# A seventh weight slot in the room of the padded keys and values, half-array score tiles in one run, and what the plan makes of both

## The chip, the cores and the metric

The program runs on the eight cores of one Trainium2 chip, each with its own share of the rows and without exchange between them. The time is the device time of the slowest core, in microseconds. Times before, in three runs: 2335.66, 2335.61 and 2332.11 us, median 2335.61 us.

## What is computed

Four layers over two prompts of 4096 frames and eight samples of 16 frames, width 2048. Cut to what matters here:

```
h = rms_norm(x, norm_g);  z = h @ w_in          # split among three head groups
# A: GLU, causal depthwise conv (31), layer norm, swish, w_pw, SiLU gate
# B: 16 query heads x 64, 2 KV heads, window of 128 frames in 64-frame chunks
s = einsum('...ikgd,...jkd->...kgij', q, k) * SWA_SCALE + bias
m = max(max(s), sink);  p = exp(s - m)
w = p / (sum(p) + exp(sink - m))
o = einsum('...kgij,...jkd->...ikgd', w, v)     # times a SiLU gate
# C: 4 heads x 128 over 256 memory tokens, SiLU gate
x = x + concat([A, B, C]) @ w_out               # a final rms_norm after the last layer
```

The keys and values of B are 64 wide for each of the two KV heads, so both heads together fill the 128 partitions.

## The kernel before

Each core holds up to 1536 prompt frames (1024 of its own and the halo of the window, which shrinks by 128 frames a layer) and 16 sample frames, channels on partitions. A layer projects h in units: one unit is 128 output channels, a weight block of 128x2048 in bf16 (512 KB), multiplied in three (at the start six) column tiles of 16 matmuls each. The weight blocks go through a ring of `NSLOT` = 6 buffers, loaded by the POOL queue (L1192); block n waits until the last matmul of block n-6 is done, and until those DMA transposes have landed that the plan puts before it.

All five instruction streams come from one plan. `chart()` lists every step with its engine, an estimated cost, a rank and what it waits for, and `Chart.run()` simulates them into one fixed order for PE (TensorE), ACT, DVE, POOL and SP, and deals out the eight PSUM banks. `BANKS_HELD` says how many banks a class of steps may hold at a time. At run time each engine goes through its list in that order and waits on semaphores.

The steps of the attention group B (PE lines L1519 to L1562), per item, an item being one 64-frame chunk of a layer; there are 22+20+18+16 = 76 prompt items and four sample items:

- `("S", l, c, j)`, j = 0 to 3: one score tile, 128x384 in one PSUM bank. Its 128 rows are two heads of 64 queries. The keys stand twice, `kz0` with the lower 64 partitions filled and `kz1` with the upper 64, the rest zero, so that a matmul over all 128 partitions gives one KV head: one of 192 columns (L1533), and for the other head one of 64 (L1536) and one of 128 (L1537). Chunks 8 and 9 get a mask row added (L1535, L1539).
- DVE adds the bias and takes the maximum (L2018), ACT the exponentials (L1749), DVE the sums and the normalising (D1, D2), SP a DMA transpose (L1333).
- `("AV", l, c)`: three matmuls of 512 columns (L1560 to L1562), `VZ0` and `VZ1` being the values of one head with zeros in the other's columns.

Around it lie the other PE steps: `p` (L1473), `mkv` (L1488, L1492), `CV` (the convolution, L1600), `Sp` (L1612: the sums of the layer norm over 128 partitions in groups, with the 128x8 matrix `onesblk`, two matmuls in each of 64 steps), `PW` (L1625), `o` (L1650 to L1654), `rs` (L1664). At the start, while the blocks of x come in and are normalised (`nb`: ACT L1681, PE L1454, DVE L1879), PE works off the units in `EARLY` (12 to 16), each tile as soon as its part of x is there. At the end the last layer's norm (`hs`) scales three quarters of each group on DVE (L2161) and one quarter on POOL (L1284), and SP stores it (L1421).

## Time and profile before

| | us |
|---|---|
| median of the runs shown | 2335.61 |
| the profiled execution, its own time | 2334.25 |
| its span, core 2, the slowest | 2332.4 |
| spans of the eight cores | 2303.6 to 2332.4 |
| PE busy | 2190.0 (94%) |
| DVE busy | 1344.9 (58%) |
| ACT busy | 986.7 (42%) |
| POOL busy | 391.9 (17%) |

The time of an execution is the slowest core's span and some 2 us around it. Matmuls overlap: the time of a matmul in a row of the timeline goes on while the next one has begun, so what a matmul costs on PE is read from the starts of it and of the next, not from its duration. In a timeline row the first number is the start, the second the time from the first instruction's start to the last one's end, and in brackets stands how long the engine was idle ahead of it and what ended that.

### The profile page before, as it was taken

Reading aid. Unit: us, or ns where it says so; the run is one execution under the profiler, and the core shown is the slowest. Engines: PE = TensorE matmul, PEld = TensorE weight load, DVE = VectorE, ACT = ScalarE, POOL = GpSimd, SP = SyncE. Lnnn points to the kernel's source line nnn. Section 1 sums busy time; section 2 is a strip of 40 time slices with the busy share of each in tenths; the row PEclk is TensorE's granted clock in tenths of the full one; section 3 lists DMA queues with packets and bytes.
Section 4 is the critical chain, followed back from the end, with each engine's and each line's share of the span. In section 5 each row is a group of like instructions: output and inputs, shape, how many; then the busy total and the mean of one; then the engine's idle time right before and its main releaser. Section 6 shows DMA issues by size and latency. Waiting matters only on the chain.

```text
span 2332.4 us, 46665 instructions; the slowest of 8 cores (2303.6 to 2332.4 us)
## 1 busy us (share of the span) xinstructions
PE 2190.0 (94%) x14880; PEld 1295.8 (56%) x15004; DVE 1344.9 (58%) x4027; ACT 986.7 (42%) x2889; POOL 391.9 (17%) x486
## 2 busy tenths in 40 slices
PE   5899999999999999999999999999999999789996
PEld 4555545445545655555555565555555666456564
DVE  5625897843362359886336147876445247656545
ACT  4425555423341355563334145454334246344333
POOL 0110232000002104310000302420000211421003
PEclk9999999999999999999999999999999999899998
DMA  9576687637876767794787776887487686786575
GB/s 239 127 124 111 114 147 121 121 69 177 205 165 114 128 117 125 134 150 92 146 211 174 125 130 115 137 137 137 94 214 187 121 146 125 123 102 133 124 151 170
DMA packets 346286, 325.42 MB, mean 140 GB/s; under 512 B 234368, under 2 KB 294208, under 8 KB 343488
## 3 DMA queue, kind: packets, MB, share of 16 engines
q0 software_dynamic: 42080, 141.63, 38.6%
q1 hardware_dynamic: 303968, 180.82, 32.7%
q8 instruction: 125, 2.05, 0.4%
q14 instruction: 113, 0.93, 0.2%
HBM read 356.11 MB, written 61.81 MB: 179 GB/s over the span
## 4 chain that ended last, share of the span: by engine, by line
PE 74%; DVE 10%; issue 6%; DMA 5%; ACT 3%; SPq 1%; DVEq 0%; POOL 0%; ACTq 0%; POOLq 0%
PE ps L1473 44%; PE ps L1651 10%; PE ps L1654 10%; DMA ring<-w_in_r 2%; DVE hx L1879 2%; PE ps L1600 1%; DMA gy<-xb 1%; PE ps L1492 1%; PE ps L1488 1%; DMA za<-cd 1%; DVE za L2119 1%; PE ps L1533 1%; PE ps L1625 1%; DVE hx L2158 1%; DVE hx L2042 1%
## 5 line engine op out<-in xcount | busy, mean ns | idle before, releaser
L1473 PE MATMUL ps<-hx,ring 128*128 128x464 bf16 (+11 forms) x7451 | 1357.6, 335 | 30.1 <-DVE hx L1879 10.6
L1473 PEld LDWEIGHTS ps<-hx,ring 128*128 128x128 bf16 x7536 | 711.4, 99 | 548.7 <-issue 43.6
L1651 PE MATMUL ps<-gy,ring 128*128 128x448 bf16 (+4 forms) x1536 | 306.5, 334 | 0.0
L1749 ACT ACTIVATE hx<-ps,negm 128x192 bf16<-128x192 f32 x608 | 248.6, 427 | 109.6 <-DVE negm L2018 97.5
L1654 PE MATMUL ps<-gy,ring 128*128 128x512 bf16 (+6 forms) x1497 | 290.7, 336 | 2.9 <-DVE gy L2133 0.9
L2018 DVE CUSTOM_DVE_ANT_0 ps<-ps,biasP_s,der 128x192 f32<-128x192 f32 x608 | 219.7, 419 | 107.4 <-PE ps L1537 85.9
L1651 PEld LDWEIGHTS ps<-gy,ring 128*128 128x128 bf16 x1536 | 147.9, 97 | 118.1 <-issue 0.7
L1654 PEld LDWEIGHTS ps<-gy,ring 128*128 128x128 bf16 x1536 | 147.6, 98 | 117.9 <-issue 3.8
L1192 POOL DMA_DIRECT2D ring<-w_in_r x152 | 82.5, 546 | 758.4 <-PE ps L1473 274.5
L1821 ACT ACTIVATE hx<-za,par 128x448 bf16<-128x448 f32 (+4 forms) x144 | 94.1, 654 | 268.5 <-DVE za L2141 268.5
L2150 DVE TENSOR_TENSOR za<-za 128x448 f32<-128x448 f32 (+6 forms) x180 | 106.6, 592 | 171.4 <-ACT za L1832 169.4
L1726 ACT ACTIVATE th<-ps 128x512 f32<-128x512 f32 (+6 forms) x192 | 98.1, 512 | 234.7 <-PE ps L1473 188.7
L2141 DVE TENSOR_TENSOR za<-ps,za 128x512 f32<-128x512 f32 (+6 forms) x192 | 112.0, 583 | 116.9 <-PE ps L1651 116.8
L1230 POOL TENSOR_TENSOR za<-maskJ_s,wc 128x1280 bf16<-128x1280 bf16 x64 | 150.2, 2348 | 119.9 <-PE ps L1600 100.8
L1942 DVE SCALAR_TENSOR_TENSOR gt<-th,ps 128x448 bf16<-128x448 f32 (+6 forms) x144 | 83.3, 578 | 109.2 <-ACT th L1726 108.7
L1710 ACT ACTIVATE gy<-ps 128x448 bf16<-128x448 f32 (+6 forms) x105 | 50.2, 478 | 223.2 <-PE ps L1473 223.0
L2042 DVE TENSOR_SCALAR hx<-hx,rec 128x192 bf16<-128x192 bf16 (+1 forms) x616 | 135.6, 293 | 9.5 <-DVE rec L2036 0.9
L1749 ACT ACTIVATION_READ_ACCUMULATOR hx<-ps,negm 128x1 f32 x608 | 129.1, 212 | 0.0
L1192 POOL DMA_DIRECT2D ring<-w_out_r x64 | 33.8, 528 | 492.4 <-PE ps L1651 328.2
L1778 ACT ACTIVATE zb<-ps,mneg 128x256 bf16<-128x256 f32 (+1 forms) x168 | 77.7, 473 | 58.8 <-DVE mneg L2051 58.2
L1832 ACT ACTIVATE za<-za 128x448 f32<-128x448 f32 (+6 forms) x180 | 95.2, 529 | 4.9 <-DVE za L2150 4.8
L2018 DVE DVE_READ_ACCUMULATOR2_ANT negm<- 128x1 f32 x616 | 85.6, 139 | 0.0
(176 smaller groups left out, 2309.9 us busy)
## 6 DMA issues: line engine op xcount, KB each, us to landing
ring<-w_in_r POOLq DMA_DIRECT2D x152, 512.0 KB, 8.7
ring<-w_out_r POOLq DMA_DIRECT2D x64, 512.0 KB, 7.4
ring<-w_mkv_r POOLq DMA_DIRECT2D x32, 512.0 KB, 9.6
xscr<-za SPq DMA_DIRECT2D x48, 256.0 KB, 3.3
xscr<-za SPq DMA_DIRECT2D x48, 232.0 KB, 7.2
za<-xb SPq DMA_DIRECT2D x8, 1024.0 KB, 13.7
za<-xscr SPq DMA_DIRECT2D x32, 256.0 KB, 6.1
za<-xscr SPq DMA_DIRECT2D x32, 232.0 KB, 5.8
```

The source lines that it names most:

```text
L1192: g.dma_start(out=ring[n % NSLOT][:], in_=src).then_inc(w_land[n % NSLOT], 16)
L1230: g.tensor_tensor(out=toe[gp % 2], in0=maskJ[:].rearrange("p (j h) -> p j h", j=16).unsqueeze(1).to_broadcast([128, 10, 16, 8]), in1=w.uns ...
L1473: mm_ = pe.matmul(ps[:, 0:n], lhsT=wt[:, 128 * k:128 * k + 128], rhs=hT[:, k, t0:t0 + n], start=k == 0, stop=k == KC - 1)
L1651: mm_ = pe.matmul(ps[:, 0:nm], lhsT=w, rhs=y, start=False, stop=q == 3 and k == 3)
L1654: mm_ = pe.matmul(ps[:, 0:n], lhsT=w, rhs=y, start=q == 0 and k == 0, stop=False)
L1726: ac.activation(out=t[:, 0:n], in_=ps[:, 0:n], func=AF.Tanh, scale=0.5).then_inc(th_set, 1)
L1749: x = ac.activation(out=P[b][:, o:o + 192], in_=ps[:, 192 * kv:192 + 192 * kv], func=AF.Exp, bias=negm[b][:, q:q + 1], scale=-1.0, accum_o ...
L1832: ac.activation(out=sqt[r % 2][:, 0:n], in_=x[:, 0:n], func=AF.Square).then_inc(xo_sq, 1)
L2018: x = dv.tensor_tensor_reduce(out=sc, in0=sc, in1=b, scale=-1.0, scalar=der[l % 2][:, o + q:o + q + 1], op0=ALU.add, op1=ALU.min, accum_ou ...
L2042: x = dv.tensor_scalar(out=p, in0=p, scalar1=rec[a % 2][:, q:q + 1], scalar2=None, op0=ALU.mult)
L2141: dv.tensor_tensor(out=x[:, 0:n], in0=ps[:, 0:n], in1=x[:, 0:n], op=ALU.add).then_inc(ps_done(ev), 1)
L2150: dv.tensor_tensor(out=acc[:, a0:a0 + n], in0=acc[:, a0:a0 + n], in1=sqt[r % 2][:, 0:n], op=ALU.add).then_inc(acc_add, 1)
```

## The change

What it does:

1. Keys: one `kz` in place of `kz0` and `kz1`, with no zeros. A score matmul now takes 64 partitions, `rows = slice(64*kv, 64*kv+64)`, of queries and keys. Values: one `VV` in place of `VZ0` and `VZ1`; the first two matmuls of an AV step write 64 partitions of the output each, from 64 columns of `VV`. The third (`VB`) stays as it is. The same for the sample (`kzs`, `VZs`). The copies into them are one where there were two, seven of eight zero fills at the start go, and two of seven small loads a layer.
2. The room that this frees in `hx` holds a seventh ring buffer, `NSLOT = 7`. `EARLY` takes in unit 17.
3. The four score tiles of an item are multiplied in one run: PE waits for four free banks, then issues all twelve matmuls, x from 0 to 3, the two KV heads in turn. A bank now holds the scores of one KV head for two x, where it held both heads of one x. DVE and ACT go through them in the new order. A sample's scores take two banks, one a head. `BANKS_HELD["score"]` is 4.
4. `onesblk` becomes 128x128, so an Sp matmul has 128 output rows, of which the first 8 are read as before.
5. The final scaling is all on DVE, four quarters in one instruction, with another rank; POOL's part goes.
6. The mask constant doubles, since the sum that brings it in now runs over 64 partitions.
7. The plan's costs change (`S_ITEM`, AV, the copies), and with them, with the banks and with the seventh slot, the order of all five engines.

```diff
-NSLOT = 6
+NSLOT = 7
-MASKED = -480000.0
+MASKED = -960000.0
...
-    onesblk = (p_[:, None] % 8 == np.arange(8)[None, :]).astype(np.float32) / 512
+    onesblk = (p_[:, None] % 8 == np.arange(128)[None, :] % 8).astype(np.float32) / 512
...
-EARLY = range(12, 17)
+EARLY = range(12, 18)
...
-BANKS_HELD = {"main": 5, "score": 3, "conv": 2, "side": 2}
+S_ITEM = 0.54
+BANKS_HELD = {"main": 5, "score": 4, "conv": 2, "side": 2}
...
-                took = mm(384) + 0.01
-                if ch in (8, 9):
-                    took += 0.11
+                took = 0.01 if j < nj - 1 else S_ITEM if nj == 4 else 0.3
+                if ch in (8, 9) and j == 3:
+                    took += 0.22
...
-            add(PE, ("AV", l, ch), mm(512, 3) if nj == 4 else mm(128, 4), (1, a), ...
+            add(PE, ("AV", l, ch), mm(512, 2) + 0.13 if nj == 4 else mm(128, 2) + 0.13, (1, a), ...
...
-                    elif 1 < n < NSLOT:
-                        e.wait_ge(x_land[n - 1], 16)
+                    elif 1 < n < NSLOT:
+                        e.wait_ge(x_land[(n - 1) % 5], 16 * ((n - 1) // 5 + 1))
...
+                    begin(ev)
+                    last = 1 if c == "s" else 3
+                    if j < last:
+                        continue
+                    part = [("S", l, c, h) for h in range(last + 1)]
...
-                    pe.matmul(ps[:, 0:192], lhsT=q, rhs=kz0[:, ka:kb + 64], start=True, stop=clear)
...
-                    pe.matmul(ps[:, 192:256], lhsT=q, rhs=kz1[:, kb:kb + 64], start=True, stop=True)
-                    mm_ = pe.matmul(ps[:, 256:384], lhsT=q, rhs=kz1[:, ka:kb], start=True, stop=clear)
...
+                    for x in range(4):
+                        for kv in range(2):
+                            own = part[x - x % 2 + kv]
+                            ps, rows = psb[bank[own][0]], slice(64 * kv, 64 * kv + 64)
+                            q = gB[rows, x, c - 2].rearrange("p h q -> p (h q)")
+                            o = 192 * (x % 2)
+                            if kv == 0:
+                                mm_ = pe.matmul(ps[:, o:o + 192], lhsT=q, rhs=kz[rows, ka:kb + 64], start=True, stop=clear)
+                            else:
+                                pe.matmul(ps[:, o:o + 64], lhsT=q, rhs=kz[rows, kb:kb + 64], start=True, stop=True)
+                                o += 64
+                                mm_ = pe.matmul(ps[:, o:o + 128], lhsT=q, rhs=kz[rows, ka:kb], start=True, stop=clear)
...
-                        pe.matmul(ps[:, :], lhsT=VZ0[:, (rc - 2) % 8, :], rhs=pv[:, 0], start=True, stop=False)
-                        pe.matmul(ps[:, :], lhsT=VZ1[:, (rc - 2) % 8, :], rhs=pv[:, 2], start=False, stop=False)
+                        pe.matmul(ps[0:64, :], lhsT=VV[:, (rc - 2) % 8, 0:64], rhs=pv[:, 0], start=True, stop=False)
+                        pe.matmul(ps[64:128, :], lhsT=VV[:, (rc - 2) % 8, 64:128], rhs=pv[:, 2], start=True, stop=False)
...
-                        mm_ = pe.matmul(ps[0:8, 0:2 * n], lhsT=onesblk[:], rhs=sqc_of(l)[:, :, gg, :],
+                        mm_ = pe.matmul(ps[:, 0:2 * n], lhsT=onesblk[:], rhs=sqc_of(l)[:, :, gg, :],
...
-                    add(DVE, ("hs", l, i, g), on_dve(3 * w), (0.5, i, g), aft)
-                    add(POOL, ("hs", l, i, g), 0.2 + 0.0029 * w, (0, i, g), ...
+                    add(DVE, ("hs", l, i, g), on_dve(4 * w), (1, 5, i, g), aft)
```

Where it moves instructions, first on PE in layer 0, at the first items of the attention. L1533 to L1537 (L1535 to L1539 after the change) are score matmuls, `ps` and a number the PSUM bank; the other rows are projections. Before:

```order
L1492 MATMUL ps6<-ring1,za 128x128 x32
L1533 MATMUL ps3<-hx,gy 128x192
L1536 MATMUL ps3<-hx,gy 128x64
L1537 MATMUL ps3<-hx,gy 128x128
L1473 MATMUL ps4<-hx,ring2 128x448 x4
L1533 MATMUL ps1<-hx,gy 128x192
L1536 MATMUL ps1<-hx,gy 128x64
L1537 MATMUL ps1<-hx,gy 128x128
L1473 MATMUL ps4<-hx,ring2 128x448 x12
```

And with the change, the first item there:

```order
L1484 MATMUL ps1<-hx,za 128x128 x32
L1465 MATMUL ps7<-hx,ring0 128x448 x4
L1535 MATMUL ps0<-hx,gy 128x192
L1537 MATMUL ps4<-hx,gy 128x64
L1539 MATMUL ps4<-hx,gy 128x128
L1535 MATMUL ps0<-hx,gy 128x192
L1537 MATMUL ps4<-hx,gy 128x64
L1539 MATMUL ps4<-hx,gy 128x128
L1535 MATMUL ps5<-hx,gy 128x192
L1537 MATMUL ps6<-hx,gy 128x64
L1539 MATMUL ps6<-hx,gy 128x128
```

Tiles stood singly or in small groups among the projections; now the twelve matmuls of an item stand together over four banks, the two heads in turn on different banks.

Second, PE at the start, in the last part of the incoming x. L1454 (L1446) is the norm of a block of x, L1473 (L1465) a projection, 16 matmuls to a tile. Before:

```order
L1473 MATMUL ps7<-hx,ring3 128x256 x16
L1473 MATMUL ps5<-hx,ring4 128x256 x4
L1454 MATMUL ps2<-zb,onesD 128x128 x16
L1473 MATMUL ps5<-hx,ring4 128x256 x12
L1473 MATMUL ps6<-hx,ring0 128x464 x16
```

And with the change:

```order
L1465 MATMUL ps1<-hx,ring4 128x256 x12
L1446 MATMUL ps0<-zb,onesD 128x128 x16
L1465 MATMUL ps1<-hx,ring4 128x256 x4
L1465 MATMUL ps5<-hx,ring5 128x256 x16
L1465 MATMUL ps6<-hx,ring0 128x464 x12
```

Five of the six tiles of the unit in buffer 5 (unit 17, 960 of its 1424 columns) now stand ahead of the first 464-column tile; before, all of it stood behind the five tiles of 464 columns.

Third, DVE at the very end. L2141 (L2144) takes an output tile out of PSUM, L2150 (L2153) adds up squares for the last norm, L2161 (L2164) is the final scaling. Before:

```order
L2161 TENSOR_TENSOR hx<-hx,za 128x3x384
L2141 TENSOR_TENSOR za<-ps,za 128x208
L2161 TENSOR_TENSOR hx<-hx,za 128x3x384
L2150 TENSOR_TENSOR za<-za 128x208 x4
L2161 TENSOR_TENSOR hx<-hx,za 128x3x208 x4
```

And with the change:

```order
L2164 TENSOR_TENSOR hx<-hx,za 128x4x384
L2144 TENSOR_TENSOR za<-ps,za 128x208
L2153 TENSOR_TENSOR za<-za 128x208
L2164 TENSOR_TENSOR hx<-hx,za 128x4x384
L2153 TENSOR_TENSOR za<-za 128x208
L2164 TENSOR_TENSOR hx<-hx,za 128x4x384
L2164 TENSOR_TENSOR hx<-hx,za 128x4x208 x4
```

The sums of squares no longer wait behind all the scalings of the middle tile.

## Rows read from the trace of the kernel before

**Rows 1.** The page: busy times, and the chain that ended last by engine.
```profile
PE 2190.0 (94%) x14880; PEld 1295.8 (56%) x15004; DVE 1344.9 (58%) x4027; ACT 986.7 (42%) x2889; POOL 391.9 (17%) x486
...
PE 74%; DVE 10%; issue 6%; DMA 5%; ACT 3%; SPq 1%; DVEq 0%; POOL 0%; ACTq 0%; POOLq 0%
```

**Rows 2.** Spans and mean granted clock of two cores of the first die.
```profile
core 1: 2303.6 us, clock 0.987
core 2: 2332.4 us, clock 0.983
```

**Rows 3.** Core 2 by stretch: length, busy times, granted clock, DMA share, GB/s.
```profile
240.00:360.00 120.00, 111.92 (x745) 62.25 (x752) 103.26 (x339) 62.56 (x246) 39.63 (x36) 0.99 0.75 131
...
1990.00:2070.00 80.00, 63.42 (x511) 40.47 (x509) 50.81 (x189) 34.89 (x136) 34.31 (x34) 0.89 0.71 116
```

**Rows 4.** Waits of PE on core 2: us in total, times, longest.
```profile
PE ps L1533 <- DVE cst L2081: 10.5, 2, 9.9
PE ps L1473 <- DMA ring<-w_in_r: 9.4, 4, 6.1
...
PE ps L1533 <- ACT hx L1749: 0.6, 1, 0.6
```

**Rows 5.** Timeline of PE on core 2: two AV matmuls, then a score tile.
```profile
251.76 0.38 PE L1560 MATMUL ps<-hx 128*128 128x512 bf16 x1
251.97 0.38 PE L1561 MATMUL ps<-hx 128*128 128x512 bf16 x1
...
256.92 0.25 PE L1533 MATMUL ps<-hx,gy 128*128 128x192 bf16 x1
257.00 0.19 PE L1536 MATMUL ps<-hx,gy 128*128 128x64 bf16 x1
257.03 0.22 PE L1537 MATMUL ps<-hx,gy 128*128 128x128 bf16 x1
257.09 0.25 PE L1533 MATMUL ps<-hx,gy 128*128 128x192 bf16 x1
```

**Rows 6.** Timeline of PE, core 2: a 16-row and an 8-column matmul among full ones.
```profile
235.30 0.22 PE L1550 MATMUL ps<-hx,VZs 128*128 128x128 bf16 x1
235.45 0.22 PE L1551 MATMUL ps<-hx,VZs 16*128 16x128 bf16 x1
...
276.69 0.38 PE L1562 MATMUL ps<-hx 128*128 128x512 bf16 x1
277.00 0.47 PE L1612 MATMUL ps<-za,onesblk_s 128*8 128x364 bf16 x2
277.40 0.98 PE L1473 MATMUL ps<-hx,ring 128*128 128x480 bf16 x4
```

**Rows 7.** Counts, by form: busy, mean ns, and the exponentials on ACT.
```profile
L1537 PE MATMUL ps<-hx,gy 128*128 128x128 bf16 x304 | 61.9, 221 | 0.0
...
L1560 PE MATMUL ps<-hx 128*128 128x512 bf16 x76 | 29.1, 383 | 0.7 <-ACT hx L1749 0.6
...
L1612 PE MATMUL ps<-za,onesblk_s x128: 274/303/512, 272.4 to 2104.6; 128*8 128x364 bf16 x32, 128*8 128x332 bf16 x32, 128*8 128x300 bf16 x32, 128*8 128x268 bf16 x32
...
L1749 ACT ACTIVATE hx<-ps,negm 128x192 bf16<-128x192 f32 x608 | 248.6, 427 | 109.6 <-DVE negm L2018 97.5
```

**Rows 8.** Timeline of PE on core 2 at the start, rows with idle time before.
```profile
61.81 3.35 PE L1473 MATMUL ps<-hx,ring 128*128 128x256 bf16 x16 [5.42 <-DVE hx L1879]
...
77.51 1.47 PE L1473 MATMUL ps<-hx,ring 128*128 128x256 bf16 x12 [1.66 <-DVE hx L1879]
...
85.13 1.05 PE L1454 MATMUL ps<-zb,onesD 128*128 128x128 bf16 x16 [0.92 <-ACT zb L1681]
...
89.79 1.05 PE L1454 MATMUL ps<-zb,onesD 128*128 128x128 bf16 x16 [1.42 <-ACT zb L1681]
```

**Rows 9.** Timeline of core 2 at the end.
```profile
2315.87 1.86 DVE L2161 TENSOR_TENSOR hx<-hx,za 128x1152 f32<-128x1152 f32 x1
...
2320.72 1.03 PE L1664 MATMUL ps<-za,onesD 128*128 128x208 f32 x2 [5.79 <-DVE za L2150]
```

More of the change, by code:

```diff
@@ L271, in main_events @@
     for m in q[3:]:
-        out += [("p", l, m, i) for i in range(3)]
+        if l or m not in EARLY:
+            out += [("p", l, m, i) for i in range(3)]
         if m >= q[4]:
@@ L556, in chart @@
         if m == 12:
-            add(ACT, ev, on_act(w, 2) + (0.22 if end else 0), (0, n), [fin, (DVE, ("zero",)), (SP, ("okv", l - 1)) if l and end else None], frees=ev)
+            add(ACT, ev, on_act(w) + (0.22 if end else 0), (0, n), [fin, (SP, ("okv", l - 1)) if l and end else None], frees=ev)
         elif m == 13:
@@ L668, in chart @@
                     aft += [(SP, ("T",) + olds), (DVE, ("D2",) + olds)]
[L669 removed]
+                add(ACT, ("S", l, ch, j), 0.82 if nj == 4 else 0.4, (3, l, a, 0), aft, frees=("S", l, ch, j))
             fs = (DVE, ("S", l, ch, nj - 1))
@@ L807, in chart @@
                 else:
-                    add(DVE, ("hs", l, i, g), on_dve(3 * w), (0.5, i, g), aft)
-                    add(POOL, ("hs", l, i, g), 0.2 + 0.0029 * w, (0, i, g), [(ACT, ("rs", l, i)), (POOL, ("hs", l, i, g - 1)) if g else (POOL, ("hs", l, i - 1, 3)) if i else None])
-                    add(SP, ("ys", l, i, g), 0.45, (0, i, g), [(DVE, ("hs", l, i, g)), (POOL, ("hs", l, i, g))], moves=(0.0066 * w, 2.0))
+                    add(DVE, ("hs", l, i, g), on_dve(4 * w), (1, 5, i, g), aft)
+                    add(SP, ("ys", l, i, g), 0.45, (0, i, g), [(DVE, ("hs", l, i, g))], moves=(0.0066 * w, 2.0))
         if l + 1 < L:
@@ L819, in chart @@
                 add(DVE, ("mn", l + 1, b), 2.2, (2, -1, b), [(POOL, ("mn", l + 1, b)), (DVE, ("hs", l, 2, 3))])
-    scores = [("S", l, ch, j) for l, ch in ITEMS for j in ([0] if ch == "s" else range(4))]
+    scores = [("S", l, ch, j) for l, ch in ITEMS for j in range(2 if ch == "s" else 4)]
     mem_scores = [("MS", l, t, hp) for l, t in MEMS for hp in range(2)]
@@ L902, in s_last @@
     l, c = ITEMS[g]
-    return ("S", l, c, 0 if c == "s" else 3)
+    return ("S", l, c, 1 if c == "s" else 3)
 class Seen:
@@ L962, in build_body @@
     zb = sb("zb", [128, ZB], U8)
-    ring = [sb("ring%d" % i, [128, KC * 128], BF16) for i in range(NSLOT)]
+    ring = [sb("ring%d" % i, [128, KC * 128], BF16)[:] for i in range(NSLOT - 1)]
     biasP = sb("biasP_s", [128, 4, 384], BF16)
@@ new lines, in _ @@
+                    begin(ev)
[3 more added lines that the diff above has]
+                    part = [("S", l, c, h) for h in range(last + 1)]
+                    if c == "s":
+                        for kv in range(2):
+                            ps, rows = psb[bank[part[kv]][0]], slice(64 * kv, 64 * kv + 64)
+                            q = gy[rows, 4 * GW + 11264:12 * GW]
+                            pe.matmul(ps[:, 0:128], lhsT=q, rhs=kzs[rows, :], start=True, stop=True)
+                            pe.matmul(ps[:, 128:144], lhsT=q, rhs=kz[rows, TW:W], start=True, stop=True).then_inc(done(part[kv]), 1)
@@ L1537, in _ @@
-                    mm_ = pe.matmul(ps[:, 256:384], lhsT=q, rhs=kz1[:, ka:kb], start=True, stop=clear)
-                    if not clear:
-                        mm_ = pe.matmul(ps[:, 256:384], lhsT=onesD[:], rhs=mrow[:, c - 8, :], start=False, stop=True)
-                    mm_.then_inc(done(ev), 1)
+                    for x in range(4):
+                        for kv in range(2):
+                            own = part[x - x % 2 + kv]
[8 more added lines that the diff above has]
+                                mm_ = pe.matmul(ps[:, o:o + 128], lhsT=q, rhs=kz[rows, ka:kb], start=True, stop=clear)
+                            if not clear:
+                                mm_ = pe.matmul(ps[:, o:o + 128], lhsT=onesD[rows, :], rhs=mrow[rows, c - 8, :], start=False, stop=True)
+                            if x % 2:
+                                mm_.then_inc(done(own), 1)
@@ L2031, in _ @@
                     n = 2 if c == "s" else 8
-                    freed(e, ("S", l, c, 0 if c == "s" else 3))
+                    freed(e, ("S", l, c, 1 if c == "s" else 3))
                     e.wait_ge(ske_set, a + 1)
```

125 lines of the change are left out of this document (53 added, 72 removed).

## The prediction

> **What bounds the kernel now.** I read the page first: PE is busy for 2190.0 us of 2332.4, and it holds 74% of the chain that ended last, where DVE has 10% [rows 1]. So PE's own work is the length of this kernel, and what shortens it counts until another wait ends later. Then the cores: the slowest, core 2, takes 28.8 us more than core 1 [rows 2] for the same work, so there is also a part that isn't work but waiting. The stretches say where. In layer 0's attention (240 to 360 us) PE is busy for 111.9 us of 120, with DVE at 103.3, so PE leads and DVE is close behind. In layer 3's (1990 to 2070 us) PE is busy for only 63.4 us of 80, at a granted clock of 0.89 [rows 3]; there it waits. The list of PE's waits names two that could be weights and DMA: 9.4 us for weight blocks, 10.5 us for the convolution's scratch buffer [rows 4]. For a free PSUM bank of a score tile it waited once, 0.6 us (ACT L1749) [rows 4].
>
> Last I took what a matmul costs on PE, from start to start in the timeline: 512 columns 0.21 to 0.22 us (0.215 below), 192 columns 0.08, 64 columns 0.03, a score tile 257.09 - 256.92 = 0.17, by its three columns counts 0.168 [rows 5].
>
> **A change of the array's shape has a price, and the trace has it.** A 512-column matmul starts at 276.69 and should be followed at 276.905; the 8-column-wide L1612 starts at 277.00, 0.095 us late. Its two matmuls of 364 columns stream for 0.307 us, the next full one comes after 0.400, 0.093 late. A matmul on 16 rows comes 0.15 us after a 128-column one that streams for 0.056, 0.094 late [rows 6]. So going into a smaller shape costs about 0.093 us, coming out of it the same, whether rows or columns are cut. The Trainium skill ("TensorEngine Tiling (Array Packing)", Key Properties) says that changing the tiling mode drains TensorE; by that rule alone the change would be a loss at every step that it adds, and the trace agrees that the drain is there.
>
> **The change part by part**, on PE's path.
>
> Sp with 128 output columns: 64 steps of two matmuls (128 in all) [rows 7], of which all but one stood among full-shape matmuls: 127 changes of shape go, 127 x 0.093 = **11.8 us**. The matmuls stream as many columns as before.
>
> Score tiles: four by 0.168 = 0.67 us an item before. Now a head's matmuls use rows 0 to 63 and the other's rows 64 to 127. If the two halves stream at the same time, an x costs 192 columns (0.08 us), four 0.32, one more 64-column start 0.03, and two changes of shape 0.19: 0.54 us. That is 0.13 less, over 76 items (304 tiles [rows 7]) **9.9 us**. The trace has no two matmuls side by side, so I bound it: if they run one after another the item costs 0.67 + 0.19, a loss of 14.1 us; if they overlap and the changes of shape vanish, 0.35, a gain of 24.3 us. I take the value between, since the shape price is read and the two halves have separate rows, separate banks and separate operands, with the heads issued in turn. Of the masks, eight items by eight matmuls of 128 columns (0.056 each), half goes: **1.8 us**.
>
> AV: three by 0.215 = 0.645 us before, 76 times [rows 7]. Now the first two write different halves of the columns and take 0.215 together, then comes a change of shape to the full third; with the one ahead, 0.43 + 0.19 = 0.62: **1.9 us**. Bounds as above: a loss of 14.1 us without overlap, a gain of 16.3 us without the price of the shape. The same page (Restrictions) says that column tiling switches fast weight loading off; by it AV would lose its gain if the two narrow loads showed, and it moves the sum by less than the bounds do. The four sample items: their AV had four shape changes and now has three with half the streaming, their scores gain two; together **0.5 us**.
>
> That is 25.9 us of PE work. In layers 0 to 2 I let all of it reach the end, since PE is the busiest there. Layer 3 has 16 of the 76 items and 16 of the 64 Sp steps, about 6 us of the gain, and PE waits there for 16.6 us of 80; half of the 6 is lost. **23 us** remain.
>
> Start: PE is idle before the blocks of x for 5.42, 1.66, 0.92 and 1.42 us [rows 8], while unit 17 waits its turn behind. Five of its tiles now stand ahead: 448 columns in the gap of 5.42 (16 x 448 columns at 0.08 per 192, 3.0 us), two tiles of 256 (3.4 us) against the other gaps, 4.0 us, of which I count 2. **5 us**. What it could cost: the seventh weight block is a transfer among those of x, which fill the DMA queues then. It is asked for only when the sixth block of x has landed, and PE waits for DVE's normalising then, not for a transfer (two of the four rows name DVE L1879 and none a DMA), so I cost it at nothing; without that cover it could take back up to the 5 us.
>
> End: DVE's sums of squares wait behind two scalings, the last one 1.86 us, and PE idles 5.79 us for them [rows 9]. With the new order one of the scalings comes later, and four quarters on DVE take about what POOL's quarter took beside three: **2 us**.
>
> Seventh slot: one unit more ahead of PE. PE waited 9.4 us for weights on core 2; half of it goes, **5 us**. The time is that of the slowest core, and this is what sets core 2 apart. The wait of 9.9 us for the scratch buffer is behind the same DMA queues and can go either way; I leave it.
>
> Four banks at once: PE now waits for all four before the first matmul. Behind that wait stand the projections, since PE's list is fixed. Each tile of scores is freed by two exponentials (0.427 us each [rows 7]) and their two sums. The least that it can cost is nothing, as before with 0.6 us in all; I take **3 us against**.
>
> What else goes is off the path: ACT's double copy of the keys, DVE's double copy of the values (ACT is at 42%, DVE at 58%), zero fills while PE waits for x, two small loads a layer. Should DVE become the engine that PE waits for, the copies would count, for at most a few us.
>
> Sum: 23 + 5 + 2 + 5 - 3 = 32 us, from the profiled execution's 2334.25 us to 2302. The median of the runs is 1.4 us above that execution, so I say **2303 us**. About 0.2% (4.7 us) is what a measurement of this kernel can tell from no change.
>
> **The rivals.**
>
> *More than counted* (0.13). The changes of shape cost less at 64 rows or 64 columns than at 16 and 8, or the better plan removes more waiting in layer 3. For it: the largest idle time is there, 16.6 us in one stretch. Half of the 28.8 us in which price and overlap could do better (14.4 each for scores and AV) and 5 us of waits: 2303 - 19, about 2284.
>
> *The halves overlap only in part* (0.15). The 64-column matmul of the second head could not finish before the 192-column one ahead of it, and the 128-column one begins behind both. An x then costs 192 + 128 columns, 0.133 us, an item 0.53 + 0.03 + 0.19 = 0.75, more than the 0.67 of before; 0.21 worse than forecast, 76 times, 16 us: 2319. The Trainium skill ("TensorE: Matmul & The Clock Gate", What overlaps and what doesn't) has matmuls start and end strictly in program order, and no row here shows two at once, so I can't exclude it. Against it: in the pipelined rows the long matmul's end is mostly its latency.
>
> *The saved time turns into waits* (0.12). DVE is busy for 103 of 120 us in layer 0's attention and the convolution's chain goes over DVE, POOL and DMA. If of PE's work only the Sp gain comes through (12 us less) and neither the seventh slot nor the end gives anything (7 us less), it is 2322.
>
> *No overlap at all* (0.05), the change doing in effect nothing that it says: scores and AV lose 14.1 us each where 9.9 and 1.9 were counted, the masks' 1.8 stays out: 42 us worse, 2345, slower than before.
>
> *Four banks at once hold PE up* (0.06). This is the other side. A run of scores is released by the slowest of four banks; the place is the attention of every layer, and PE's projections queue behind. If every item waits for one more tile's exponentials, 2 x 0.427 us, that is 65 us, 2368; it decides against the change from 0.42 us an item on (32 us over 76 items), and below 0.36 us the result is faster by more than the noise. For it: the class held three banks and may now hold four of eight, beside the convolution's two and two more. Against it: one wait of 0.6 us before.
>
> **How the numbers follow.** The forecast itself has 0.49. The range leaves out most of the last two rivals and the outermost part of the first: **2278 to 2328 us**. Faster by over 0.2%: the forecast, the first three rivals (0.89) less what of the third falls into the noise, 0.87. Slower: most of the last two and a little of the third, 0.08. Within 0.2%: 0.05.
>
> **What would show it.** In the timeline after: a run of twelve score matmuls, first start to the next projection's start, in 0.54 us, and 0.1 us between the last full matmul and the first of the run; in it the starts of the two heads a few hundredths apart. An Sp step with no gap on either side. AV in about 0.62. PE's waits: none of note for ACT's exponentials before the first score line, and less than 5 us for weight blocks. The 464-column tiles at the start beginning no later than before, with five of six tiles of unit 17 done. I am wrong if the run takes 0.75 or more, or if waits on ACT or DVE ahead of the scores sum to over 30 us.

## The result: 0.7 per cent faster, half of what was forecast

| | before | after |
|---|---|---|
| median of all runs beside each other, us | 2330.45 | 2315.78 |
| the same kernel again on another chip, us | 2326.56 | 2308.54 |
| ratio on the first chip | | 0.9927, 95% interval 0.9905 to 0.9950 |
| ratio on the second | | 0.9924, 95% interval 0.9902 to 0.9946 |
| spans of the cores in the profiled execution, us | 2303.6 to 2332.4 | 2301.4 to 2314.2 |

The ratio is some 17 us of the kernel before; 32 were forecast, to 2303. Executions in which one die ran at a lower clock (two of the seven after; without them the median is 2314.35) are left out of all ratios, and of the times given for the experiments. Each ratio's interval is some 0.2% either way, so two kernels are told apart from 0.3% on, 7 us. In the page of the kernel after, the first row is the busy times, the last the chain that ended last, by engine:

```profile
PE 2184.4 (94%) x15052; PEld 1264.9 (55%) x15052; DVE 1338.0 (58%) x3994; ACT 974.0 (42%) x2877; POOL 366.2 (16%) x466
...
PE 69%; DVE 12%; DMA 7%; issue 7%; ACT 4%; DVEq 0%; SPq 0%; ACTq 0%; POOL 0%; POOLq 0%
```

PE's busy time fell by 5.6 us against [rows 1], though that compares core 2 with core 0; in the chain PE holds 69% where it held 74%, and DVE, DMA and issue have more. That is the first sign: part of the work that went was replaced by other links.

**The scores and AV.** The timeline of PE after, core 0: a projection, the twelve score matmuls, a projection, and an AV step.

```profile
246.90 4.48 PE L1465 MATMUL ps<-hx,ring 128*128 128x512 bf16 x20
251.31 0.25 PE L1535 MATMUL ps<-hx,gy 64*128 64x192 bf16 x1
251.32 0.20 PE L1537 MATMUL ps<-hx,gy 64*128 64x64 bf16 x1
251.36 0.22 PE L1539 MATMUL ps<-hx,gy 64*128 64x128 bf16 x1
251.41 0.24 PE L1535 MATMUL ps<-hx,gy 64*128 64x192 bf16 x1
...
251.61 0.22 PE L1539 MATMUL ps<-hx,gy 64*128 64x128 bf16 x1
251.76 1.74 PE L1465 MATMUL ps<-hx,ring 128*128 128x464 bf16 x8
253.43 0.40 PE L1566 MATMUL ps<-hx 128*64 128x512 bf16 x1
253.44 0.40 PE L1567 MATMUL ps<-hx 128*64 128x512 bf16 x1
253.77 0.39 PE L1568 MATMUL ps<-hx 128*128 128x512 bf16 x1
254.00 0.75 PE L1465 MATMUL ps<-hx,ring 128*128 128x464 bf16 x3
```

The second head's first matmul starts 0.01 us behind the first head's, and the run takes 251.76 - 251.31 = 0.45 us, with the change of shape ahead of it 0.54. The two of AV start 0.01 us apart as well; but from the pair to the full third it is 0.34 us and from there to the projection 0.23. To take the shape change ahead in, I measured each step from the end of the projection's row before it to the start of the projection behind it, on core 1. In these rows a matmul's modelled end lies 0.166 us after it has stopped streaming (0.38 us for 512 columns that cost 0.213), so that much is added to have the step's cost. The 35 AV steps with projections on both sides have 0.495 + 0.166 = 0.66 us, 41 of the kernel before 0.484 + 0.166 = 0.65. So AV lost 0.01 us a step where 0.025 was to be gained. A run of scores (43) has 0.38 + 0.17 = 0.545, against 4 x 0.17 = 0.68 before; an Sp step 0.29, where it was 0.46 to 0.47.

**The waits.** PE's waits after, core 0 (us in total, times, longest):

```profile
PE ps L1465 <- DMA ring<-w_in_r: 11.3, 5, 6.2
...
PE ps L1465 <- DVE gy L2075: 7.3, 6, 2.7
PE ps L1465 <- DVE cst L2084: 6.3, 4, 2.7
PE ps L1465 <- DVE hx L1883: 5.7, 4, 2.3
PE ps L1465 <- DVE gt L1946: 3.9, 3, 1.6
PE ps L1535 <- ACT zb L1782: 3.7, 3, 2.5
```

The scores wait for little (L1535, 3.7 us). The new thing is the projections, L1465: they wait for a bank that DVE frees late, behind its evictions of the convolution (L2084) and of the memory attention (L2075). On one core such a list is mixed with chance, so I summed the lists of all eight cores, by what released PE, and divided by eight (the profiled execution of before, the second one of after; the rows are the largest, not all):

```
PE's waits, us, mean of 8 cores      before   after   b_tiny  a_tiny
all releasers, whole run             109.8    108.4   90.7    74.6
all releasers, 160 to 1580 us         33.6     42.9   23.9    21.3
   DVE, after the convolution (cst)    2.5      9.6    0.0     0.7
   DVE, memory attention, gates (gy)   3.2      8.6    0.0     3.0
   ACT, after exponentials (hx)        1.6      5.2    0.1     1.9
   DVE (hx) and DVE (gt)               0.3      6.6    0.0     3.1
   POOL (za)                           8.6      0.6    3.2     0.2
   DVE (za)                           11.2      7.0   12.2    11.0
DMA, weight blocks, whole run          6.6      6.2    6.5     6.0
```

The two columns on the right are experiments told below (b_tiny over the four cores of one die). A second account, over slices of 20 us: PE's busy time times its granted clock is its work at full clock, the rest is idle time or lost clock. Mean of the eight cores, before and after (second execution): work 2171.8 and 2154.9, idle 122.6 and 122.3, clock lost 20.7 and 22.2, span 2315.1 and 2299.4. So 17 us of work went; idle time did not fall in sum, although the start (34.8 to 30.6, up to 160 us) gave 4 us back and what comes after 1720 us gave 7 (48.6 to 42.0). From 2120 us on it is 26.0 to 17.3, but 4.5 us of that is a wait of every core before the pointwise projection of layer 3 (PE ps L1625), which the new order has moved ahead of 2120 us (L1631, 5.9 us). The middle took the rest again: between 500 and 1580 us idle time rose from 20.8 to 32.4, and 3 us of clock went with it. (A window of time doesn't hold quite the same work in both kernels, since their orders differ. The first profiled execution of after has 4.5 us more idle time in all, and the same 32.4 in this stretch.)

**The slow cores.** In the kernel before, cores 0, 2 and 6 are the slowest (2321.2, 2332.4 and 2323.5 us), and they alone have a wait of 6.0 to 9.9 us at 2078 to 2090 us, on core 2 the first row of [rows 4]. Ahead of it DVE stood still until the convolution's scratch transfer was through:

```profile
2089.44 0.44 DVE L2081 SCALAR_TENSOR_TENSOR cst<-ps,par 128x268 f32<-128x268 f32 x1 [10.61 <-DMA cd<-cst]
```

After the change no core of either profiled execution has such a wait of DVE for this transfer above 3.6 us. PE's waits on the first score line are 4.0 to 5.1 us a core, where they were 5.7 and, on those three, 11.6 to 15.6. Over all the executions on the second chip the mean core gained 13 us and the slowest 17.

**One place, in full.** Between 900 and 950 us, layer 1's attention, core 1 of each kernel (length, busy PE, PEld, DVE, ACT, POOL with counts, granted clock, DMA share, GB/s). Before:

```profile
900.00:950.00 50.00, 46.22 (x339) 27.23 (x337) 45.70 (x158) 27.76 (x110) 19.50 (x18) 1.00 0.75 132
```

After:

```profile
900.00:950.00 50.00, 39.06 (x274) 23.44 (x271) 43.99 (x111) 21.63 (x84) 26.47 (x20) 0.90 0.53 100
```

PE is idle for 11 us of 50 and its granted clock falls to 0.90 there, part of the stretch at 1.2 GHz instead of 2.4; before, it stayed at 2.4. DVE is busy for 44 us, but with 111 instructions in place of 158. What it does with its time stands in its timeline after, core 1, where the eight instructions of L2045 are one row:

```profile
901.60 1.31 DVE L2037 TENSOR_TENSOR ske<-sums,ske 128x8 f32<-128x8 f32 x1
903.01 0.20 DVE L2039 RECIPROCAL rec<-ske 128x8 f32<-128x8 f32 x1
903.32 3.89 DVE L2045 TENSOR_SCALAR hx<-hx,rec 128x192 bf16<-128x192 bf16 x8
907.13 1.27 DVE L2054 TENSOR_REDUCE mneg<-ps 128x2 f32<-128x512 f32 x2
908.33 0.48 DVE L2084 SCALAR_TENSOR_TENSOR cst<-ps,par 128x332 f32<-128x332 f32 x1
```

In the same microseconds POOL, and then PE:

```profile
900.54 2.34 POOL L1229 TENSOR_TENSOR za<-maskJ_s,wc 128x1280 bf16<-128x1280 bf16 x1 [0.66 <-PE ps L1606]
...
904.58 2.38 POOL L1229 TENSOR_TENSOR za<-maskJ_s,wc 128x1280 bf16<-128x1280 bf16 x1 [0.87 <-PE ps L1606]
```
```profile
908.96 1.33 PE L1465 MATMUL ps<-hx,ring 128*128 128x352 bf16 x4 [2.74 <-DVE cst L2084]
```

An addition of eight numbers takes 1.31 us and ends when POOL's multiply ends (902.9); elsewhere it takes 0.17. The eight multiplies by the row's reciprocal take 3.89 us. Alone they take 1.52, as in

```profile
161.16 1.52 DVE L2045 TENSOR_SCALAR hx<-hx,rec 128x192 bf16<-128x192 bf16 x8
```

so they took 2.37 us more, the length of one multiply on POOL; the longest single one on this core has 2.76 us. POOL's L1229 builds the weight matrix of the convolution, 64 times, 2.35 us each. DVE stands still until it is over, L2084 comes late, the bank is not free, PE waits 2.74 us. Over the whole run of this core the same shows: of the instructions of L2037, L2045 and L2065, the 51 that overlap an L1229 have means of 1.61, 1.12 and 1.66 us, the 813 others never more than 0.50. By these means DVE is held for 58 us. But the kernel before has 54 us of the same on its core 1. So the change didn't bring the hold. What differs is where PE's waits fall. The Trainium skill ("SBUF — State Buffer", Who interferes with whom) says that GpSimd and VectorE share a pair of ports under an exclusive lock, that a VectorE instruction with two SBUF inputs contends with a GpSimd one that reads SBUF, and that a tensor_scalar in a two-port mode is blocked for the whole of a GpSimd instruction that was issued first; these rows agree: two SBUF inputs in L2037, 1.31 us for 0.17, a tensor_scalar in L2045.

### The profile page after: what moved, and what is told of

Its sections match the earlier page's. It is cut to its first block, busy times and chain, and to the rows that moved or that the text cites. A ratio compares the mean times of both kernels' runs of the same rounds, so it can differ in the third digit from the quotient of the medians.

```text
span 2314.2 us, 46810 instructions; the slowest of 8 cores (2301.4 to 2314.2 us)
## 1 busy us (share of the span) xinstructions
PE 2184.4 (94%) x15052; PEld 1264.9 (55%) x15052; DVE 1338.0 (58%) x3994; ACT 974.0 (42%) x2877; POOL 366.2 (16%) x466
## 4 chain that ended last, share of the span: by engine, by line
PE 69%; DVE 12%; DMA 7%; issue 7%; ACT 4%; DVEq 0%; SPq 0%; ACTq 0%; POOL 0%; POOLq 0%
PE ps L1465 41%; PE ps L1657 10%; PE ps L1660 10%; DMA ring<-w_in_r 2%; DVE hx L2045 2%; PE ps L1484 1%; PE ps L1480 1%; DMA cd<-cst 1%; DMA za<-cd 1%; PE ps L1631 1%; DVE hx L1883 1%; ACT hx L1753 1%; PE ps L1606 1%; DVE gt L1946 1%; DVE za L2111 1%
## 5 line engine op out<-in xcount | busy, mean ns | idle before, releaser
L1465 PE MATMUL ps<-hx,ring 128*128 128x512 bf16 (+11 forms) x6528 | 1169.1, 334 | 37.8 <-DMA ring<-w_in_r 11.3
L1465 PEld LDWEIGHTS ps<-hx,ring 128*128 128x128 bf16 x6528 | 614.9, 98 | 493.2 <-issue 56.6
L1657 PE MATMUL ps<-gy,ring 128*128 128x448 bf16 (+4 forms) x1344 | 268.3, 334 | 0.0
L1660 PE MATMUL ps<-gy,ring 128*128 128x512 bf16 (+6 forms) x1344 | 261.4, 337 | 0.0
L1465 PE MATMUL ps<-hx 128*128 128x464 bf16 (+9 forms) x1056 | 201.2, 342 | 3.3 <-DVE cst L2084 1.8
L2153 DVE TENSOR_TENSOR za<-za 128x448 f32<-128x448 f32 (+6 forms) x180 | 105.2, 585 | 170.9 <-ACT za L1836 168.9
L1657 PEld LDWEIGHTS ps<-gy,ring 128*128 128x128 bf16 x1344 | 129.6, 98 | 103.6 <-issue 0.7
L1660 PEld LDWEIGHTS ps<-gy,ring 128*128 128x128 bf16 x1344 | 129.2, 98 | 102.3 <-issue 2.2
L2144 DVE TENSOR_TENSOR za<-ps,za 128x512 f32<-128x512 f32 (+6 forms) x192 | 111.9, 583 | 116.4 <-PE ps L1657 114.6
L1229 POOL TENSOR_TENSOR za<-maskJ_s,wc 128x1280 bf16<-128x1280 bf16 x64 | 150.1, 2346 | 96.1 <-PE ps L1606 91.2
L1193 POOL DMA_DIRECT2D ring<-w_in_r x130 | 70.6, 545 | 569.9 <-DMA hx<-hx 190.9
L1465 PEld LDWEIGHTS ps<-hx 128*128 128x128 bf16 x1056 | 101.0, 99 | 84.1 <-issue 8.2
L2045 DVE TENSOR_SCALAR hx<-hx,rec 128x192 bf16<-128x192 bf16 (+1 forms) x616 | 139.6, 300 | 9.1 <-DVE rec L2039 0.5
```

Of the source, the lines that this page charges most:

```text
L1229: g.tensor_tensor(out=toe[gp % 2], in0=maskJ[:].rearrange("p (j h) -> p j h", j=16).unsqueeze(1).to_broadcast([128, 10, 16, 8]), in1=w.uns ...
L1465: mm_ = pe.matmul(ps[:, 0:n], lhsT=wt[:, 128 * k:128 * k + 128], rhs=hT[:, k, t0:t0 + n], start=k == 0, stop=k == KC - 1)
L1657: mm_ = pe.matmul(ps[:, 0:nm], lhsT=w, rhs=y, start=False, stop=q == 3 and k == 3)
L1660: mm_ = pe.matmul(ps[:, 0:n], lhsT=w, rhs=y, start=q == 0 and k == 0, stop=False)
L2045: x = dv.tensor_scalar(out=p, in0=p, scalar1=rec[a % 2][:, q:q + 1], scalar2=None, op0=ALU.mult)
L2144: dv.tensor_tensor(out=x[:, 0:n], in0=ps[:, 0:n], in1=x[:, 0:n], op=ALU.add).then_inc(ps_done(ev), 1)
```

## The experiments

The first four ask whether PE's saved time reaches the end at all (theory A: it does; B: it turns into waits for banks freed late). The kernel after once more, without an edit:

> The changed kernel once more, as the measure for the other three of this group. Every theory: 0.9905 to 0.995 of the kernel before.

2308.54 us, ratio 0.9924 (0.9902 to 0.9946). It stands above beside the first.

Then the ones matrix back at 8 columns in the kernel after, so that Sp changes shape again:

```diff
-    onesblk = (p_[:, None] % 8 == np.arange(128)[None, :] % 8).astype(np.float32) / 512
+    onesblk = (p_[:, None] % 8 == np.arange(8)[None, :]).astype(np.float32) / 512
...
-                        mm_ = pe.matmul(ps[:, 0:2 * n], lhsT=onesblk[:], rhs=sqc_of(l)[:, :, gg, :],
+                        mm_ = pe.matmul(ps[0:8, 0:2 * n], lhsT=onesblk[:], rhs=sqc_of(l)[:, :, gg, :],
```

> The changed kernel with the Sp matmuls back at 8 output columns; nothing else moves, since the plan's costs for them are the same. Theory A (saved PE time reaches the end, and only scores and AV gave less than counted): the 127 changes of shape come back, about 12 us more than the changed kernel. Theory B (what PE saves in the attention stretches turns into waits for PSUM banks that DVE and ACT free late): clearly less than 12 us, 3 to 6 us more, with PE's idle time smaller by the rest.

2311.26 us, ratio 0.9942 (0.9920 to 0.9963). PE's work at full clock is 10.3 us more than in the kernel after, as the price of the shapes says; its idle time is 4.5 us less, and the mean core 5 us longer. The slowest core's time is 3 to 4 us longer. That is within theory B's 3 to 6, but the two ratios' intervals overlap and two executions of one kernel differ by as much idle time as these two kernels, so this run alone decides little.

The opposite edit in the kernel before, 128 columns:

> The kernel before with the Sp matmuls at 128 output columns and nothing else. Theory A: about 12 us less than the kernel before. Theory B, with the roomier banks of the kernel before: 6 to 12 us less, more than the same part is worth in the changed kernel.

2325 us, ratio 0.9996 (0.9980 to 1.0012). PE's work fell by 10.1 us, its idle time rose by 7.9 (3.9 between 500 and 1580 us, 4.2 between 1720 and 2120) and 1.2 us of clock went. The interval leaves out theory A's 12 us and B's 6 to 12 as well: less came through than either said. This is the plainest run of the group. One edit, no other order, 10 us less to do for the busiest engine, and the end doesn't move. In the kernel before, too, PE's work was not what set the end.

The matmuls of a run head by head, which was to take the overlap of the two halves away:

```diff
-                    for x in range(4):
-                        for kv in range(2):
+                    for kv in range(2):
+                        for x in range(4):
```

> The changed kernel with each item's matmuls issued head by head (four of the first head, then eight of the second), so that the halves of the array can't stream side by side. The same instructions, banks and plan. Both theories: a run in the timeline takes 0.85 us where it took 0.54. Theory A: 76 x 0.3 = 23 us more. Theory B: less, 8 to 15 us, as part of the longer run falls into time in which PE waited anyway.

2311 us, ratio 0.9948 (0.9925 to 0.9972), which can't be told from the kernel after. But it took nothing away. The program issues L1535 four times, then L1537 and L1539 in turn; the trace of the weight loads, core 4, shows the second head's between the first's:

```profile
253.16 0.09 PEld L1535 LDWEIGHTS ps<-hx,gy 64*128 64x128 bf16 x1 [0.42 <-issue]
253.17 0.09 PEld L1537 LDWEIGHTS ps<-hx,gy 64*128 64x128 bf16 x1
253.17 0.10 PEld L1535 LDWEIGHTS ps<-hx,gy 64*128 64x128 bf16 x1
253.19 0.10 PEld L1539 LDWEIGHTS ps<-hx,gy 64*128 64x128 bf16 x1
```

The matmuls stand in the same order, and the run takes 0.46 us from its first start to the next projection, not 0.85. The trace shows the two row halves advancing side by side although the program names them one after the other; whether the engine did that or something ahead of it changed the order, no run here separates. So this run says nothing on whether PE's time counts; it says that the turns of the heads are not needed.

Next, what makes DVE late (theory C: POOL's multiply; D: DVE's own load). The multiply cut to a tenth for 14 of 16 groups of a layer, in the kernel after and in the one before:

```diff
+                    r = 10 if gp < 2 else 1
...
-                    g.tensor_tensor(out=toe[gp % 2], in0=maskJ[:]...to_broadcast([128, 10, 16, 8]),
-                                    in1=w.unsqueeze(2).to_broadcast([128, 10, 16, 8]), op=ALU.mult).then_inc(toe_set, 1)
+                    g.tensor_tensor(out=toe[gp % 2][:, 0:r], in0=maskJ[:]...to_broadcast([128, r, 16, 8]),
+                                    in1=w[:, 0:r].unsqueeze(2).to_broadcast([128, r, 16, 8]), op=ALU.mult).then_inc(toe_set, 1)
```

> The changed kernel with GpSimd's multiply that builds the convolution's weight matrix cut to a tenth of its elements for 14 of the 16 groups of a layer (the convolution's weights of those groups are left out, TensorE's work stays). Theory C: what eats the saved TensorE time of layers 1 and 2 is VectorE held up while that multiply runs (2.34 us each: eight copies of 0.25 us took 3.89 us at 903.3, a 0.17 us addition 1.31 us), so that it frees PSUM banks late, TensorE waits 2.7 us at a time near 905 to 945, and its granted clock falls there. C expects the waits on VectorE between 900 and 950 to be gone (under 2 us), granted clock 1.0 there, VectorE's busy time lower by some 40 us, and 2293 us, 15 less than the changed kernel. Rival D: VectorE is simply given more than it can do in those stretches, whatever GpSimd does: at most 3 us less (2305), and the clock still falls near 920.

> The same cut in the kernel before (the convolution's weights of 14 of 16 groups of a layer left out). Its TensorE waits in layers 1 and 2 are 21 us per core against the changed kernel's 32, and its clock hardly falls there. Theory C: some 5 us less than the kernel before (2321), so that the change is worth 28 us with the multiply cut in both, against 18 with it. Rival D: 2324 to 2326, and the change stays worth 18 us.

a_tiny: 2261.69 us, ratio 0.9721 (0.9695 to 0.9748). b_tiny: ratio 0.9898 (0.9857 to 0.9940), 2299.1 us. C's direction held and its size did not: 47 us less than the kernel after instead of 15, and 24 less than the kernel before (by the ratio; 25 between medians) instead of 5. The 28 that later expectations name is too high. D's two numbers are far off. The place from above, core 1 of a_tiny:

```profile
900.00:950.00 50.00, 50.00 (x387) 29.86 (x386) 42.32 (x166) 30.67 (x121) 10.60 (x23) 1.00 0.86 148
```

No idle time, the clock at 2.4 GHz, 166 instructions on DVE in 42 us. The groups of DVE's multiplies over the run, core 1 (busy us, mean ns), in the kernel after (second execution):

```profile
L2045 DVE TENSOR_SCALAR hx<-hx,rec 128x192 bf16<-128x192 bf16 x608 | 137.8, 302 | 8.7 <-DVE rec L2039 0.5
L2065 DVE TENSOR_SCALAR zb<-zb,mrec 128x256 bf16<-128x256 bf16 x152 | 56.5, 434 | 4.4 <-DVE mrec L2061 0.5
```

and in a_tiny:

```profile
L2046 DVE TENSOR_SCALAR hx<-hx,rec 128x192 bf16<-128x192 bf16 x608 | 118.5, 269 | 8.7 <-DVE rec L2040 0.5
L2066 DVE TENSOR_SCALAR zb<-zb,mrec 128x256 bf16<-128x256 bf16 x152 | 34.2, 288 | 4.4 <-DVE mrec L2062 0.5
```

DVE's busy time is 1271 us instead of 1339, for the same instructions; with the cut in the kernel before it is 1286 instead of 1345. That POOL's own result came earlier is not what helped the kernel after: there PE waits 0.6 us a core for POOL between 160 and 1580 us, and for weight blocks as long in both. (In the kernel before, 5 of the us that came are waits for POOL.) And now compare the pair: with the multiply cut, PE waits 23.9 us between 160 and 1580 in the kernel before and 21.3 in the one after (the table above), where it was 33.6 and 42.9, and the change is worth 2299.1 - 2261.7 = 37 us (41 by the ratios, whose intervals leave some 11 us either way), where it was 17 with the multiply in both. On the mean core of the two traces it is 37 as well: 17 of work, 16 of idle time, 4 of clock. So some 20 us of what the change saves was lost to these waits. Which move of the plan makes the kernel after more sensitive to a hold that both have, no run took apart.

The seventh slot alone taken back (NSLOT = 6 in the kernel after):

> The changed kernel with six weight slots instead of seven (unit 17 still among the early ones). By the prediction the seventh slot is worth 5 us: 2313, with TensorE's waits on weight blocks back at some 9 to 11 us a core and the cores further apart (28 us instead of 12). Rival: the slot is worth nothing, because the gain at the end of layer 3 comes from the plan and from the last scaling: 2308, cores 12 us apart.

Ratio 0.9987 (0.9970 to 1.0003), 2323 us: the slot is worth some 14 us, nearly three times the larger guess, and without it the rest of the change is worth next to nothing. Not by what I named, though: PE waits for ring blocks 4.8 us a core and for the block in `hx` 1.8, together 6.6 as with seven (6.2 and 0.4), and the cores of the profiled execution are 11 us apart, not 28. Idle time is higher by 5.8 us in 1080 to 1580, 6.0 in 1580 to 1720 and 5.0 at the end, with 5 us of clock. At the end, core 3 has

```profile
PE ps L1631 <- DVE za L2122: 12.4, 1, 12.4
```

a wait for DVE ahead of the pointwise projection of layer 3's convolution. With seven slots the same wait on the same core is half as long:

```profile
2106.53 1.87 PE L1631 MATMUL ps<-za,zb 128*128 128x256 bf16 x8 [5.87 <-DVE za L2122]
```

And at the end of layer 2 there is again the scratch transfer that the slow cores of the kernel before waited for, now on every core, 3.7 to 8.4 us near 1560 us, as on core 0:

```profile
1566.17 0.47 DVE L2084 SCALAR_TENSOR_TENSOR cst<-ps,par 128x300 f32<-128x300 f32 x1 [8.40 <-DMA cd<-cst]
```

Then, between 1580 and 1720, PE waits 6.3 us a core for the eviction of the memory attention (L2075), 0.3 with seven slots. It is the other order of the plan that costs; which of its moves, I did not take apart.

Last, complete kernels without the collision. The build on DVE, where the plan prices it at 0.8 us:

```diff
-            add(POOL, ("CT", l, gp), 3.3, (2, gp), aft)
+            add(DVE, ("CT", l, gp), 0.8, (1, l, gp), aft)
...
-                    g.tensor_tensor(out=toe[gp % 2], ...
+                    dv.tensor_tensor(out=toe[gp % 2], ...
```

> The changed kernel with that multiply given to VectorE in the plan (0.8 us each in its place in the order, where GpSimd took 2.34), nothing left out. Theory C: VectorE gets 64 x 0.7 = 45 us of own work and loses about as many us of being held up, but now where the plan knows of it: the waits near 900 to 950 shrink and the time falls by 5 to 10 us, to 2300. Rival D: more work on an engine that has too much already: 2315 or above, with more TensorE waits on VectorE.

Ratio 0.9952 (0.9929 to 0.9974), 2312 us: neither C's 2300 nor D's 2315 and more. DVE's two groups of multiplies are at 267 and 284 ns, so the hold is gone; the build takes 0.825 us there, 52 us in all, and DVE is busy for 1313, 26 less than in the kernel after. So DVE has given up one kind of busy time for another nearly as long, and the time doesn't show a gain. Between 160 and 1580 PE waits 43.3 us, as in the kernel after, now 12.8 of them for ACT's exponentials (5.2 in the kernel after).

The items' multiplies on ScalarE, with the build on POOL and with it on DVE; and the memory attention's multiplies on ScalarE with the build on DVE:

```diff
-                        x = dv.tensor_scalar(out=p, in0=p, scalar1=rec[a % 2][:, q:q + 1], scalar2=None, op0=ALU.mult)
+                        x = ac.activation(out=p, in_=p, func=AF.Copy, scale=rec[a % 2][:, q:q + 1])
```
```diff
-                        x = dv.tensor_scalar(out=p, in0=p, scalar1=mrec[a % 2][0:n, h:h + 1], scalar2=None, op0=ALU.mult)
+                        x = ac.activation(out=p, in_=p, func=AF.Copy, scale=mrec[a % 2][0:n, h:h + 1])
```

> The changed kernel with the eight normalising multiplies of an item moved from VectorE to ScalarE, in the program and in the plan (ScalarE 974 us busy becomes some 1150, VectorE 1338 becomes some 1215); GpSimd's multiply stays at 2.34 us. Cutting that multiply gave 47 us in the changed kernel and 28 in the one before. Theory C (VectorE held up by it): the multiplies most often held up are gone from VectorE, so a good part of the 47 us comes, 2285 to 2295. Rival E: what the cut gave was the multiply's own length, since TensorE's convolution groups wait for its result; then nothing of it comes here, 2305 to 2315. Rival F: ScalarE, which frees the score banks, becomes late in its turn: above 2315.

> Both moves at once: the items' normalising multiplies on ScalarE and the convolution's weight build on VectorE (0.825 us each there, 52 us in all), so that GpSimd and VectorE hardly meet. VectorE some 1200 us busy. Theory C: VectorE is held up by nothing and has 110 us less to do than in the run with the build alone (2311 us): 2270 to 2285, the best complete kernel of the study. Rival E gives the same number, since the build is short here too; the run with GpSimd's build kept tells the two apart. Rival F: ScalarE late, above 2305.

> The build on VectorE and only the memory attention's four normalising multiplies on ScalarE (34 us off VectorE, some 45 us onto ScalarE). VectorE some 1280 us busy. Theory C: better than the build alone (2311), by the share of VectorE's work moved, a third of what the items' multiplies would give: 2295 to 2305.

a_d2act: ratio 0.9978 (0.9948 to 1.0008), 2318 us. a_d2ct: 0.9957 (0.9919 to 0.9995), 2316 us. Rival F, both times; C's numbers are out, but a_d2act's interval reaches into rival E's 2315, so it doesn't settle E. ScalarE, core 6 of a_d2act, takes 446 ns for each of these multiplies where DVE takes 265 and the plan's formula says 0.24:

```profile
L1772 ACT ACTIVATE hx<-hx,rec 128x192 bf16<-128x192 bf16 x608 | 218.2, 446 | 40.1 <-DVE rec L2052 39.5
```

The eight of an item overlap and take 2.87 us from first start to last end, 1.52 on DVE and 1.9 in the plan, so an item's chain is 1.0 us longer than planned, and PE waits in other places (10.2 us a core between 160 and 1580 for DVE's gates, 2.8 in the kernel after). DVE's load of 1200 us instead of 1338 brought nothing here, so that load alone is not the bound either.

a_mdct: 2292 us, ratio 0.9853 (0.9805 to 0.9900), C's direction and 3 us beyond its range: the best complete kernel so far, 17 us better than the kernel after. DVE is busy for 1279 us there. In it 8.3 us of PE's waits, core 3, are for a transpose:

```profile
PE ps L1582 <- DMA zb<-zb: 8.3, 1, 8.3
```

With the multiplies at a higher price in the plan (2.0 us for 1.16; in the trace the four overlap and take 1.70):

> The run with the build on VectorE and the memory attention's multiplies on ScalarE (2291 us), with those multiplies given their measured price in the plan (2.0 us for four of 0.498 us, where the plan had 1.16). There TensorE waits 7.1 us a core for the transposes that follow them (for zb by DMA, 8.3 us in one wait), since they are planned too early. If a wrong price is what makes that wait, it goes and the time is 2283 to 2288. Rival: the plan rearranges and other waits of the same size come in its place, 2289 to 2300.

2291 us, ratio 0.9829 (0.9801 to 0.9857). The wait fell from 7.1 to 1.3 us a core as said, and waits for ACT of the same size came (zb 23.7 to 28.5, th 0.5 to 2.4): the rival's outcome, no difference that shows.

## Why the prediction came out as it did

- *A change of shape costs 0.093 us*: right. 10.1 and 10.3 us of work for Sp in two runs, 11.8 counted.
- *Scores, 0.54 us a run*: right, 0.45 and the change ahead of it. That they overlap only in part, or not at all, fell with the first timeline. That four banks at once hold PE up fell as well: 3 us more were counted, and PE's waits at the first score line fell from 8.4 us a core (5.7 without the long wait of the three slow cores) to 4.5.
- *AV, 0.62*: wrong size. It is 0.66, against 0.65: 0.8 us lost, 1.9 counted as gained. Going from the two column halves to the full third costs 0.34 - 0.215 = 0.125 us instead of the 0.093 read at 8 columns, and the projection behind comes another 0.01 late. The narrow weight loads take 106 ns for 64 columns, the full ones 95 to 98 for 128. The rule that I cited from the Trainium skill ("TensorEngine Tiling (Array Packing)", Restrictions), that column tiling switches fast weight loading off, fits these loads, and AV did lose its gain as it would have it; that the loads are why, no run shows.
- *25.9 us of PE work*: 17 in the account over slices, some 23 when scores, Sp, AV and masks are summed from their rows. The last 6 us I can't place.
- *"In layers 0 to 2 I let all of it reach the end, since PE is the busiest there"*: **this is the step that failed.** With Sp alone changed in the kernel before, 10 us of work went and the end stayed where it was. In the kernel after, waits in layers 1 and 2 rose by 11.6 us of idle time and 3 us of clock. PE's share of a stretch, 93%, said that PE had the most to do; it did not say that what stands 7% of the time was not tied to DVE's next eviction. I had DVE's 103 of 120 us before me and took it as the runner-up. The rival that named it, *the saved time turns into waits*, gave 2322 and got 0.12; its mechanism was right, its chance too low, and its price too high only because the next two terms did more than I gave them. That the time stayed in the range, at half of the gain, is in part luck: the slot gave 9 us more than counted and the slow cores' long wait went, and both hid the loss in the middle.
- *Seventh slot, 5 us, half of the waits for weights*: wrong cause and size. Those waits stayed (6.6 to 6.2 us a core); the slot is worth 14 us through the plan's order. That the slowest core would gain most did come, but not for the reason given: what set core 2 apart was the 9.9 us behind the scratch transfer, the term that I left at nothing either way, and it is gone.
- *Start, 5 us*: about right, 4.2 of idle time. *End, 2 us*: the wait that the prediction read there fell from 5.3 to 5.8 us a core to 3.7 to 4.1, as counted. Which part of it is the scaling and which the order was not tried by itself.

## What to carry to other kernels

Before counting saved time of the busiest engine, look in the busiest stretch at what releases each of its waits, and at single instructions of the runner-up that last many times their usual: busy time holds standing still, too. Here VectorE's additions with two SBUF inputs and its tensor_scalar multiplies stood still while GpSimd's multiply ran (means of 1.1 to 1.7 us for 0.16 to 0.28), so a long GpSimd instruction belongs in the price of what VectorE does beside it. A cut on one engine is best tested with the suspected stall cut in both kernels: only the pair showed that the change was worth 37 us and had been paid 17. And a stall that a cut removes need not be worth anything to move: with the same build on VectorE the hold was gone and the time was the same.

## What the runs showed of the hardware beyond that

- The two halves of the rows don't only overlap: written head by head, the twelve matmuls took 0.46 us, and the second half's stand between the first's. The Trainium skill ("TensorE: Matmul & The Clock Gate", What overlaps and what doesn't) has matmuls start and end strictly in program order; the row of the run's length is against it here, whatever the modelled ends, if the engine got the matmuls in the program's order.
- An addition of eight numbers on VectorE took 1.31 us, a multiply of 192 columns up to 2.76 us, beside one GpSimd multiply of 2.35.
- ScalarE multiplies 192 bf16 columns in SBUF in 446 ns and 256 in 498, VectorE, when it is not held, in 264 and 280. In a row they overlap: eight of 192 columns take 2.87 us on ScalarE and 1.52 on VectorE, four of 256 take 1.70 and 0.87.
- The granted clock fell to 0.90 over 50 us in which PE waited seven times for 0.5 to 2.7 us, and stayed at full level where PE idled 3.8 us of the same 50.
